# Last scores of each attention round issued inside the next round's gated products

**Profiler page.** One profiled execution on the slowest core, in us unless ns is written; L12 is line 12 of the kernel. 1 busy time (PEld: TensorE's weight loads), 2 busy tenths in 40 slices (PEclk: granted clock), 3 DMA queues, 4 the chain that ended last, 5 costly groups with the idle time before them and its releaser, 6 DMA issues.

```text
span 1013.2 us, 14459 instructions
## 1 busy us (share of the span) xinstructions
PE 992.9 (98%) x4724; PEld 806.1 (80%) x4724; DVE 678.0 (67%) x1207; ACT 436.4 (43%) x721; POOL 156.8 (15%) x270
## 2 busy tenths in 40 slices
PE   7999999999999999999999999999999999999996
PEld 6787787777888888888888886888888887777886
DVE  6787786796766756645526568398987765665755
ACT  5546666543432323323311235845552325563333
POOL 3000100100000000865000000745660000000000
PEclk9999999999999999999999999999999999999999
DMA  7254624252443333344222222322233332112322
GB/s 228 64 159 132 195 75 144 66 148 79 135 134 93 94 102 92 96 145 134 97 104 87 99 74 83 105 84 83 63 102 86 104 99 67 42 62 84 103 84 84
DMA packets 145168, 104.11 MB, mean 103 GB/s; under 512 B 4636, under 2 KB 136988, under 8 KB 145132
## 3 DMA queue, kind: packets, MB, share of 16 engines
q1 hardware_dynamic: 139792, 85.96, 28.1%
q0 software_dynamic: 5104, 17.64, 5.6%
q10 hardware_dynamic: 236, 0.06, 0.0%
HBM read 99.45 MB, written 4.19 MB: 102 GB/s over the span
## 4 chain that ended last, share of the span: by engine, by line
PE 93%; DVE 3%; ACT 2%; issue 1%; DMA 1%; SPq 0%; DVEq 0%; ACTq 0%
PE bank L570 19%; PE bank L572 19%; PE bank L571 19%; PE bank L804 4%; PE bank L803 4%; PE bank L805 4%; PE bank L548 2%; PE bank L555 2%; PE bank L636 2%; PE bank L556 2%; PE bank L557 2%; PE bank L719 1%; PE bank L721 1%; PE bank L720 1%; PE bank L610 1%
## 5 line engine op out<-in xcount | busy, mean ns | idle before, releaser
L570 PE MATMUL bank<-hH,wH 128*128 128x512 f32 x848 | 333.1, 393 | 0.8 <-DVE wL L1446 0.5
L572 PE MATMUL bank<-hH,wL 128*128 128x512 f32 x848 | 330.1, 389 | 0.0
L571 PE MATMUL bank<-hL,wH 128*128 128x512 f32 x848 | 330.0, 389 | 0.0
L1029 ACT ACTIVATE wH<-raw 128x1024 fp32r<-128x1024 f32 x156 | 165.3, 1060 | 276.6 <-PE bank L572 136.3
L1446 DVE TENSOR_TENSOR wL<-raw,wH 128x1024 fp32r<-128x1024 f32 x156 | 197.2, 1265 | 128.3 <-ACT wH L1029 127.5
L570 PEld LDWEIGHTS bank<-hH,wH 128*128 128x128 f32 x848 | 159.2, 188 | 36.3 <-issue 2.2
L571 PEld LDWEIGHTS bank<-hL,wH 128*128 128x128 f32 x848 | 159.2, 188 | 33.5 <-issue 1.0
L572 PEld LDWEIGHTS bank<-hH,wL 128*128 128x128 f32 x848 | 159.2, 188 | 33.1
L805 PE MATMUL bank<-aH,wL 128*128 (+1 forms) x176 | 68.5, 389 | 0.0
L803 PE MATMUL bank<-aH,wH 128*128 (+1 forms) x176 | 68.5, 389 | 0.0
L804 PE MATMUL bank<-aL,wH 128*128 (+1 forms) x176 | 68.5, 389 | 0.0
(11 more groups left out here) (449 smaller groups left out, 1483.2 us busy)
## 6 DMA issues: line engine op xcount, KB each, us to landing
raw<-in_w_in_dram SPq DMA_DIRECT2D x61, 512.0 KB, 3.5
mraw<-in_w_mod_dram POOLq DMA_DIRECT2D x24, 512.0 KB, 4.5
raw<-in_w_gate_dram SPq DMA_DIRECT2D x22, 512.0 KB, 3.6
raw<-in_w_up_dram SPq DMA_DIRECT2D x22, 512.0 KB, 3.6
raw<-in_w_down_dram SPq DMA_DIRECT2D x22, 512.0 KB, 3.2
raw<-in_w_out_dram SPq DMA_DIRECT2D x16, 512.0 KB, 3.6
x_tok<-in_x_dram SPq DMA_DIRECT2D x4, 512.0 KB, 5.9
rotations<-eb POOLq DMA_DIRECT2D x4, 512.0 KB, 5.0
```

Of the source, the lines that this page charges most:

```text
L570: mm(o, a, hH[:, k, :], start=(k == 0), stop=False)
L571: mm(o, a, hL[:, k, :], start=False, stop=False)
L572: ins = mm(o, b, hH[:, k, :], start=False, stop=(k == KD - 1))
L1029: return A(o, i_, ACT.Copy, scale=scale)
```

**Timings so far.**

| what | value |
| --- | --- |
| time, median of 3 runs | 1014.56 us (1014.4 to 1015.97) |
| the profiled execution's own time | 1014.74 us |
| its span in the trace | 1013.2 us |
| TensorE matmul busy | 992.9 us, 98% of the span |
| VectorE, ScalarE busy | 678.0 us (67%), 436.4 us (43%) |
| one gated product on the chain that ended last | 0.23 us |
| masked maximum (L1600), 32 in all | 281 / 488 / 693 ns shortest, median, longest |
| TensorE busy from 862.0 to 881.3 us, one attention round | 18.92 of 19.30 us |
| granted TensorE clock | 0.996 of full speed |

**Task.**

```python
g = ya @ w_glu + b_glu
ya = g[..., :SSM_WIDTH] * jax.nn.sigmoid(g[..., SSM_WIDTH:])
ya = (ya * jax.nn.silu(za)) @ w_a_o
...
logits = jnp.einsum('bqhd,bqkd->bqhk', qb, k_sel) * attn_scale
logits = jnp.where(valid[:, :, None, :], logits, -jnp.inf)
p = jax.nn.softmax(logits, axis=-1)
o = jnp.einsum('bqhk,bqkd->bqhd', p, v_sel)
...
yb = (yb * jax.nn.silu(zb)) @ w_b_o
```

**Patch.** The scores of query blocks 2 and 3 are no longer issued at the end of a round, but in the next round, after the first two terms (six matmuls) of its gated products. The first round, whose scores were all issued ahead of the rounds, is taken out of the loop and has no such part. On VectorE the gate on the attention's output moves from ahead of the eight maxima to between the fourth and the fifth. `skip_group_check` affects only how the program is built.

```diff
-            def products(s, terms):
+            def products(s, terms, all_=True):
...
-            def scores(a, q, k):
-                for b in range(TB):
+            def scores(a, q, k, bs=range(TB)):
+                for b in bs:
...
-            def att(i, last):
+            def att(i, last, begun=True):
                 sl = Slot(N_AT + 1, 0, 2, i)
                 pe.wait_ge(gfree[1], sl.gf)
-                products(sl, [(2 * k + e, yaH[:, k, :], yaL[:, k, :], PB[1 + 2 * e][:], k == 0, k == KH - 1)
-                              for e in range(2) for k in range(KH)])
+                glu = [(2 * k + e, yaH[:, k, :], yaL[:, k, :], PB[1 + 2 * e][:], k == 0, k == KH - 1)
+                       for e in range(2) for k in range(KH)]
+                if begun:
+                    products(sl, glu[:2], False)
+                    scores(i + NPAIR, qn, kn, range(2, TB))
+                    products(sl, glu[2:], False)
+                else:
+                    products(sl, glu)
...
                     freed(pe, Slot(N_AT + 1, 1, 2, i))
-                    scores(i + (NPAIR + 1), qn, kn)
-            with pe.Fori(0, NPAIR - 1) as i:
+                    scores(i + (NPAIR + 1), qn, kn, range(2))
+            att(0, False, False)
+            with pe.Fori(1, NPAIR - 1) as i:
                 att(i, False)
...
-            def head_max(a, masks):
+            def head_max(a, masks, between=None):
                 for u in range(2 * TB):
+                    if u == TB and between is not None:
+                        between()
...
-                dve.wait_ge(pv, (i + NPAIR) * 2 + 2)
-                TT(dyn(szb, i), OB[:], dyn(szb, i), MU).then_inc(o_free, 1)
-                if not last:
-                    head_max(i + (NPAIR + 1), masks)
+                def gate_out():
+                    dve.wait_ge(pv, (i + NPAIR) * 2 + 2)
+                    TT(dyn(szb, i), OB[:], dyn(szb, i), MU).then_inc(o_free, 1)
+                if last:
+                    gate_out()
+                else:
+                    head_max(i + (NPAIR + 1), masks, gate_out)
                     split_lo(Slot(N_AT + 1, 1, 2, i).next())
```

More of the change, by code:

```diff
@@ L549, in transposes @@
                 return ins
-            def products(s, terms):
+            def products(s, terms, all_=True):
                 pe.wait_ge(lo_done, s.n + 1)
                 for k, rh, rl, o, a, z in terms:
-                    mm(o, blk(wH[s.par], k), rh, start=a, stop=False)
-                    mm(o, blk(wH[s.par], k), rl, start=False, stop=False)
-                    ins = mm(o, blk(wL[s.par], k), rh, start=False, stop=z)
+                    mm(o, blk(wH[s.par], k), rh, start=a, stop=False, skip_group_check=not all_)
+                    mm(o, blk(wH[s.par], k), rl, start=False, stop=False, skip_group_check=not all_)
+                    ins = mm(o, blk(wL[s.par], k), rh, start=False, stop=z, skip_group_check=not all_)
                 if z:
```

**Predicted.** The prediction took TensorE to set the pace, with the softmax chain through VectorE and ScalarE beside it. Changes of about 0, +0.1 and +0.6 us in three rounds gave 1015.3 us, range 1013.0 to 1016.8.

**Effect.** The edit hardly moved the run time (+0.3%).

The changed kernel took 1017.85 us against 1015.75 us (medians of the runs made side by side). Two of the thirteen runs before, of 1673.64 and 3546.36 us, are slow ones and count in that median, while the ratio goes by the fast runs, whose median before is 1015.13 us. The ratio is 1.003, with a 95% interval of 1.0022 to 1.0038: slower by 2.2 to 3.9 us.

A forecast was written before the change was run, and what follows sets the result against it.

The forecast's parts named there:

- the bound: At three boundaries TensorE saves 0.3 to 0.9 us each, 2.7 at most, but in looped rounds this becomes waiting for pT.
- softmax 0.6 us later: At a boundary, six gated products delay the last scores and maxima, so nmx comes at about 903.9 instead of 903.25.
- 0, 0.1 and 0.6: Predicted added us: the two looped rounds nearly absorb the later softmax in their slack, the last round pays in full.
- the last round pays in full: In the last round TensorE already waits for pT behind y2H, so the softmax delay of 0.6 us is all added.
- TensorE waits at the boundary because the output's gate goes ahead of the first maximum: At a boundary the scores hold TensorE 3.16 us, with a wait on maxima because the 0.69 us gate goes first.
- the one at 1017.3 us: Matmul switches cost TensorE some 0.3 us each, softmax starts 1.2 us late, all three rounds pay; chance of slower 0.14.
- The other rival: The softmax chain has missed slack, so the whole 2.7 us saving comes through, 1011.9 us; chance of faster 0.14.

**Why the prediction was wrong.**

The main cause: moving the last four scores behind six gated products starts the softmax 1.2 us later at each boundary, and the chain behind the softmax, not TensorE's own work, then sets the length of the three rounds that follow. The four rounds together grew by 2.72 us (72.85 to 75.57 us), where I had summed 0.7 us. With the scores alone moved and VectorE's gate left in its old place the rounds took 75.57 us as well; with the gate alone moved, 73.12 us.

- Right: the bound. I argued that TensorE would save 0.3 to 0.9 us at a boundary and that this would end as a wait for the pT copies (of the transposed weights), because the softmax chain, through the copies y2H (the gated unit's output) and qn (the next queries) on ScalarE, had only about half a microsecond of slack. With qn and pT put ahead of y2H in the changed kernel the two looped rounds came to 18.89 and 18.85 us, 0.53 and 0.36 us under the 19.42 and 19.21 of before: this is the saving, hidden until then. The same reorder in the kernel before left its looped rounds at 19.43 and 19.21.

- Wrong: the term "softmax 0.6 us later". From the first score to the negated maxima the delay was 1.17 us at the first boundary (4.70 to 5.87 us) and 1.25 and 1.26 at the others. I let the last four scores end 0.5 to 0.8 us later, which sets TensorE's whole saving against the six products, and then put two maxima behind them. But the last four maxima run one behind the other on VectorE, 2.2 us from the start of the fifth to the read-out of the eighth (904.50 to 906.68 us after; before it was 2.2 to 2.3), so what counts is when the fifth score is there, not the eighth. Ahead of the fifth score lay only 0.26 us of the waiting that the change removes; the rest lay behind it and could not make it earlier. Six products took 1.58 us, from 861.91 to 863.49 us, and the fifth score went out 2.44 us after the first instead of 1.18. That 1.26 us is the whole shift.

- The sum follows from that one term. The slack was 0.55 us in the second round and 0.43 us in the third (ScalarE's idle time ahead of qn): 1.17 - 0.55 = 0.62 and 1.25 - 0.43 = 0.82, against 0.56 and 0.76 measured; in the last round there is no slack, 1.26 against 1.25 measured. I had put 0, 0.1 and 0.6. With three gated products ahead of the scores instead of six, the softmax started 0.68 us sooner than in the changed kernel, and each of these three rounds was 0.68 us shorter.

- Half right: the last round pays in full, but not where I put it. I named the wait for pT behind y2H. That stayed at 0.20 us, as before; the growth was a wait for thg, the tanh of the gated unit, which stands on ScalarE behind the softmax and a weight split of 1.05 us. Before, only TensorE's weight load waited for thg, 0.35 us; after, the matmul itself stood for 1.57 us. With qn and pT ahead of y2H and thg ahead of that split, the wait was 0.6 us and the last round 18.59 us; with the first of these two edits alone it was 19.52.

- Wrong, but without a part in the sum: that TensorE waits at the boundary because the output's gate goes ahead of the first maximum. With the gate alone moved, the scores still held TensorE for 3.16 us at the last boundary. What shortens this is the move of the scores, to 0.86 and 1.71 us (901.00 to 901.86 and 903.44 to 905.15).

- Of the rivals, the one at 1017.3 us (the softmax 1.2 us late, all three rounds paying) has the delay and the time nearly right, but for a reason that the runs do not bear out: a cost of 0.3 us for each switch between the kinds of matmuls. The timelines of TensorE after show a step of 0.33 us from the last of the six products to the scores (863.16 to 863.49) and one of 0.34 us from the first product behind the scores to the next (865.20 to 865.54), where 0.23 us is usual: about 0.1 us at each. That the rival came near was luck. The page TensorEngine Tiling (Array Packing) of the Trainium skill, under Key Properties, says that changing the tiling mode drains TensorE; the scores use 64 rows and the products 128, and the trace agrees in that each change shows a longer step. It doesn't show that the draining is the reason, since the scores are also in another number format (f32, the products fp32r). The other rival, slack in the chain that lets all the saving through, did not come about: the changed kernel is slower.

- Left open: the first round grew by 0.15 us, with no score in it moved. All kernels with that round outside the loop show 16.02 or 16.03 us, the kernels that keep it inside 15.87 or 15.88. The traces place it in the transposes: before, the twenty of the first round took 2.68 us (855.02 to 857.70) with no wait of a matmul, after 2.84 us (855.91 to 858.75) with a wait of 0.17 us for the first pT copy. Why that wait comes is not shown; taking the round out alone was not tried.

**What to carry to other kernels.**

When work is moved to fill a wait on the busiest engine, look at the first result that a consumer needs out of the moved piece, and at who works through the rest in one go behind it; only the waiting ahead of that first result offsets the delay. Where a side chain is as long as the round, its slack is all that such a move may use. Here it was half a microsecond, and it could be read beforehand from the idle time ahead of the copy where the chain and the main engine meet. A copy that nobody needs soon (y2H here) standing ahead of one that the main engine waits for (pT) makes the side chain longer than it has to be, but changing that order gains something only once the chain is what binds: here it took the four rounds from 75.57 to 73.29 us with the late softmax, and from 72.85 to 72.77 us without it.

**What the runs showed of the hardware.**

From the start of the first matmul of a pair of scores to the start of the maximum on it 0.64 us pass for 128 columns (861.05 to 861.69 us) and 1.06 us for 384 columns (863.49 to 864.55 us), in both cases with VectorE idle ahead of the maximum. One gated product follows another after 0.23 us, so a forecast of when a consumer starts cannot go by the pace of the matmuls alone.
